# A mixture-of-experts encoder layer: router product with the other operand stationary, and the first gather in four PSUM banks

## The diff under test

The router product swaps its operands: the 36 columns of `router_w` are stationary and 128 tokens of `h2T` move, so a tile gives 36 x 128 in PSUM, in bank 4 or 5. ScalarE copies it to `logitT`, and TensorE turns it to 128 x 36 in bank 6, where VectorE reads all four tiles. The order on TensorE is now router(0), router(1), two half tiles turned, the turns of tiles 0 and 1, router(2), two half tiles turned, the turn of tile 2, router(3), the turn of tile 3. SyncE's next load waits for the last turned half tile in place of the logits.

The first gather starts when the first of two masks is there, and its four products (s, b) have a bank each, given by `first_bank`: 2 and 3 for b = 0 (s = 0, s = 1), 0 and 1 for b = 1. The products for s = 0 come first, then both for s = 1. Register loads (`first_peak`, `first_count`, `next_peak`, `pairs`) stand between and behind these products, the token numbers (`slot_tokens(0)`) ahead of the turns, and the four turns write banks 2, 3, 6 and 5. ScalarE's copies follow the same order.

```diff
@@ -260,6 +260,9 @@
         tmpT = XW[:, 1280:1408]
         es_all = XW[:, 1456:1584]
         tmp_all = XW[:, 1584:1712]
+        logitT = XW[0:NR, 2432:2944]
+        first_bank = lambda s, b: 2 + s if b == 0 else s
+        first_turn = lambda s, b: 6 - b if s else 2 + b
         gatew = sb("gatew", [P, NT, 2])
         router_w = sb("router_w", [P, KC, NR])
         router_b = sb("router_b", [P, NR])
@@ -309,8 +312,8 @@
         sort_const_ok, sort_ready, sort_turned, places_ok, sort_done, order_ok = map(
             sem, ["sort_const_ok", "sort_ready", "sort_turned", "places_ok", "sort_done", "order_ok"])
         hi2_ok, lo2_ok = map(sem, ["hi2_ok", "lo2_ok"])
-        logits_done, gexp_in, gexp_ok, chosen_ok, pos_done, table_ok = map(
-            sem, ["logits_done", "gexp_in", "gexp_ok", "chosen_ok", "pos_done", "table_ok"])
+        logitT_done, logitT_ok, logits_done, gexp_in, gexp_ok, chosen_ok, pos_done, table_ok = map(
+            sem, ["logitT_done", "logitT_ok", "logits_done", "gexp_in", "gexp_ok", "chosen_ok", "pos_done", "table_ok"])
         pick_ok, ranked_ok, idxmm_done, idx_ok, sidx_ok = map(sem, ["pick_ok", "ranked_ok", "idxmm_done", "idx_ok", "sidx_ok"])
         row_out = [sem(f"row_out{u}") for u in range(2)]
         ht_done, hidt_ok = map(sem, ["ht_done", "hidt_ok"])
@@ -450,7 +453,7 @@
             for h in range(2):
                 load_down(1, down_src[1], h)
 
-            sp.wait_ge(logits_done, NT)
+            sp.wait_ge(job_done, job_of("h2T", 7) + 1)
             sp.wait_ge(hi2_ok, NT)
             sp.wait_ge(lo2_ok, NT)
             for h in range(2):
@@ -821,14 +824,23 @@
                 act.wait_ge(h_ok, 2 * NT + t + 1)
                 nc.scalar.activation(h2_hi[:, t, :], H[:, t, :], ACT.Copy).then_inc(hi2_ok, 1)
 
+            def logit_copy(t):
+                act.wait_ge(logitT_done, t + 1)
+                nc.scalar.activation(logitT[:, P * t:P * t + P], PS[0:NR, 4 + t % 2, P * t:P * t + P], ACT.Copy).then_inc(logitT_ok, 1)
             split_h2(0)
             for i in my_jobs("h2T"):
                 if i == 4:
                     split_h2(1)
+                    logit_copy(0)
+                    logit_copy(1)
                 job_copy(job_of("h2T", i), half_tile(h2T, i),
                          PS[:, BANK[job_of("h2T", i)], :].rearrange("p (c s) -> p c s", c=4))
             split_h2(2)
+            logit_copy(2)
             split_h2(3)
+            logit_copy(3)
 
             act.wait_ge(gexp_in, 1)
             nc.scalar.activation(gexp, gexp, ACT.Exp).then_inc(gexp_ok, 1)
@@ -838,29 +850,32 @@
             act.wait_ge(table_ok, 2)
             pairs = act.value_load(n_pairs, min_val=NE // 2, max_val=NE // 2 * LEVELS)
 
-            def rows_of(s, b, count):
+            def rows_of(s, b, count, bank=None):
+                bank = 2 + s if bank is None else bank
                 act.wait_ge(rows_done[s], count)
-                nc.scalar.activation(xg(s)[:, b, :], PS[:, 2 + s, :], ACT.Copy).then_inc(rows_ok[s], 1)
-            def xgt_of(s, b, count):
+                nc.scalar.activation(xg(s)[:, b, :], PS[:, bank, :], ACT.Copy).then_inc(rows_ok[s], 1)
+            def xgt_of(s, b, count, bank=None):
+                bank = 2 + b if bank is None else bank
                 act.wait_ge(xt2_done[s], count)
                 nc.scalar.activation(pair_xgT[:, 4 * b:4 * b + 4, :, HALF * s:HALF * s + HALF],
-                                     PS[:, 2 + b, :].rearrange("p (c u s) -> p c u s", c=4, u=2), ACT.Copy).then_inc(xgt_ok[s], 1)
+                                     PS[:, bank, :].rearrange("p (c u s) -> p c u s", c=4, u=2), ACT.Copy).then_inc(xgt_ok[s], 1)
 
             first_peak = act.value_load(peakJ[:, 0:1], min_val=0, max_val=SEQ)
             for b in range(2):
-                rows_of(0, b, b + 1)
-                with act.If(first_peak > HALF):
-                    rows_of(1, b, b + 1)
-                with act.Else():
-                    act.sem_inc(rows_ok[1], 1)
-            for b in range(2):
-                xgt_of(0, b, b + 1)
+                rows_of(0, b, b + 1, first_bank(0, b))
             with act.If(first_peak > HALF):
                 for b in range(2):
-                    xgt_of(1, b, b + 1)
+                    rows_of(1, b, b + 1, first_bank(1, b))
+            with act.Else():
+                act.sem_inc(rows_ok[1], 2)
+            for b in range(2):
+                xgt_of(0, b, b + 1, first_turn(0, b))
+            with act.If(first_peak > HALF):
+                for b in range(2):
+                    xgt_of(1, b, b + 1, first_turn(1, b))
             with act.Else():
                 act.sem_inc(xgt_ok[1], 2)
 
@@ -1206,7 +1221,7 @@
             reduce = nc.vector.tensor_reduce
             dve.wait_ge(router_in, 64)
             dve.wait_ge(logits_done, NT)
-            link(tt(lg, PS[:, 4, 0:NT * NR].rearrange("p (t c) -> p t c", t=NT),
+            link(tt(lg, PS[:, 6, 0:NT * NR].rearrange("p (t c) -> p t c", t=NT),
                     router_b[:, :].unsqueeze(1).to_broadcast([P, NT, NR]), ALU.add))
             gl, el = lg[:, :, 0:NG], lg[:, :, NG:NR]
 
@@ -1690,24 +1705,33 @@
                 dense_out("xo", i, "xo1", yT_hi, aT_lo)
 
             def router(t):
+                cols = slice(P * t, P * t + P)
                 waits_evac(pe, job_of("h2T", 2 * t + 1))
                 for k in range(KC):
-                    last = nc.tensor.matmul(PS[:, 4, NR * t:NR * t + NR], h2T[:, k, P * t:P * t + P], router_w[:, k, :],
+                    last = nc.tensor.matmul(PS[0:NR, 4 + t % 2, cols], router_w[:, k, :], h2T[:, k, cols],
                                             start=(k == 0), stop=(k == KC - 1))
-                last.then_inc(logits_done, 1)
+                last.then_inc(logitT_done, 1)
+            def turn_logits(t):
+                pe.wait_ge(logitT_ok, t + 1)
+                nc.tensor.transpose(PS[:, 6, NR * t:NR * t + NR], logitT[:, P * t:P * t + P], ident[0:NR, 0:NR]).then_inc(logits_done, 1)
 
             for i in range(4):
                 transpose_h("h2T", i, 2)
             dense_out("xo", 7, "xo1", yT_hi, aT_lo)
             pe.wait_ge(router_in, 64)
             router(0)
+            router(1)
             transpose_h("h2T", 4, 2)
             transpose_h("h2T", 5, 2)
-            router(1)
+            turn_logits(0)
+            turn_logits(1)
+            router(2)
             transpose_h("h2T", 6, 2)
             transpose_h("h2T", 7, 2)
-            router(2)
+            turn_logits(2)
             router(3)
+            turn_logits(3)
 
             pe.wait_ge(consts_ok, 1)
             pe.wait_ge(chosen_ok, 1)
@@ -1719,12 +1743,12 @@
                 last = nc.tensor.matmul(PS[:, 5, P:P + NE], ones[:, :], chosen[:, t, :], start=(t == 0), stop=(t == NT - 1))
             last.then_inc(pos_done, 1)
 
-            def gather(s, b):
+            def gather(s, b, bank=None):
+                bank = 2 + s if bank is None else bank
                 for t in range(NT):
                     for part in range(2):
-                        last = nc.tensor.matmul(PS[:, 2 + s, :], picked[:, s, t, :], h2_half(part, b)[:, t, :],
+                        last = nc.tensor.matmul(PS[:, bank, :], picked[:, s, t, :], h2_half(part, b)[:, t, :],
                                                 start=(t == 0 and part == 0), stop=(t == NT - 1 and part == 1))
                 last.then_inc(rows_done[s], 1)
 
@@ -1734,10 +1758,11 @@
                     last = nc.tensor.matmul(PS[:, 7, 0:3], ranked(u)[:, t, :], numbers[:, t, :], start=(t == 0), stop=(t == NT - 1))
                 last.then_inc(idxmm_done, 1)
 
-            def turn_rows(s, b):
+            def turn_rows(s, b, bank=None):
+                bank = 2 + b if bank is None else bank
                 for c in range(4):
-                    last = nc.tensor.transpose(PS[:, 2 + b, P * c:P * c + P], xg(s)[:, b, c::4], ident[:, :])
+                    last = nc.tensor.transpose(PS[:, bank, P * c:P * c + P], xg(s)[:, b, c::4], ident[:, :])
                 last.then_inc(xt2_done[s], 1)
 
             def turn_pair_rows(count, peak):
@@ -1753,31 +1778,43 @@
                 with pe.Else():
                     pe.sem_inc(xt2_done[1], 2)
 
-            pe.wait_ge(pick_ok, 2)
+            pe.wait_ge(pick_ok, 1)
             pe.wait_ge(hi2_ok, NT)
             pe.wait_ge(lo2_ok, NT)
-            gather(0, 0)
-            pe.wait_ge(table_ok, 2)
+            for b in range(2):
+                gather(0, b, first_bank(0, b))
+            pe.wait_ge(table_ok, 1)
             first_peak = pe.value_load(peakJ[:, 0:1], min_val=0, max_val=SEQ)
             with pe.If(first_peak > HALF):
-                gather(1, 0)
+                pe.wait_ge(pick_ok, 2)
+                for b in range(2):
+                    gather(1, b, first_bank(1, b))
             with pe.Else():
-                pe.sem_inc(rows_done[1], 1)
-            pe.wait_ge(rows_ok[0], 1)
```

(31 more changed lines are left out.)

## The computation

```python
g_logits = (xt @ w_group) + b_group                      # 512 x 4
g_prob = softmax(g_logits); _, g_idx = top_k(g_logits, 1)
e_logits = ((xt @ w_router) + b_router).reshape(T, 4, 8)
e_sel = take_along_axis(e_logits, g_idx[:, :, None], axis=1)[:, 0]
top_v, top_i = top_k(e_sel, 2); top_w = softmax(top_v)
gate = ...                                               # two experts of one group for each token
for g in range(4):
    for e in range(8):
        hid = silu(xt @ w_gate[g, e]) * (xt @ w_up[g, e])
        y = y + (gate[:, g, e:e + 1] * hid) @ w_down[g, e]
h = layer_norm(ALPHA * h + y, ln3_g, ln3_b)
```

## The kernel as it stood

| what | value |
|---|---|
| time, median of 3 runs | 1028.62 us (1026.98 to 1030.6) |
| the profiled execution | 1031.38 us, span 1029.7 us |
| PE busy | 960.9 us (93%) |
| DVE busy | 434.0 us (42%) |
| ACT busy | 269.2 us (26%) |
| mean granted TensorE clock | 0.976 of full |

### Its profile

The page is one execution under the profiler, slowest core; times in us unless marked ns, Lnnn a source line. Parts: engine busy times, 40 slices in busy tenths (PEclk is TensorE's granted clock), DMA queues, the critical chain, the costliest instruction groups (busy, mean ns, idle before and its releaser), DMA issues.

```text
span 1029.7 us, 15915 instructions
## 1 busy us (share of the span) xinstructions
PE 960.9 (93%) x5116; PEld 600.2 (58%) x5117; DVE 434.0 (42%) x1116; ACT 269.2 (26%) x556; POOL 113.2 (11%) x133
## 2 busy tenths in 40 slices
PE   6989999898899998986899999999999999999986
PEld 6768888566687985776544444444444444444442
DVE  3972132675647426175243433332233332333326
ACT  4432222866541233111211111112111221111110
POOL 0600000300005000344000000000000000000001
PEclk9989999999999999995899999999999999999998
DMA  9643322212112212248069999999999999999935
GB/s 346 233 106 127 119 82 81 73 34 81 61 34 89 99 49 82 53 165 341 28 230 419 419 420 421 422 422 422 421 419 422 423 422 352 414 422 422 423 121 225
DMA packets 55758, 255.90 MB, mean 249 GB/s; under 512 B 9312, under 2 KB 11360, under 8 KB 31136
## 3 DMA queue, kind: packets, MB, share of 16 engines
q1 hardware_dynamic: 49888, 248.60, 60.4%
q0 software_dynamic: 2752, 4.20, 1.2%
q10 hardware_dynamic: 3072, 2.46, 0.8%
HBM read 248.89 MB, written 11.34 MB: 253 GB/s over the span
## 4 chain that ended last, share of the span: by engine, by line
PE 82%; DVE 9%; ACT 3%; issue 2%; POOL 1%; DMA 1%; SPq 0%; ACTq 0%; DVEq 0%; POOLq 0%
PE PS L1789 22%; PE PS L1799 12%; PE PS L1727 8%; PE PS L1427 8%; PE PS L1429 8%; PE PS L1428 7%; PE PS L1534 2%; PE PS L1740 2%; PE PS L1550 2%; DVE w_lo L966 2%; PE PS L1840 1%; PE PS L1649 1%; PE PS L1695 1%; PE PS L1417 1%; PE PS L1791 1%
## 5 line engine op out<-in xcount | busy, mean ns | idle before, releaser
L1791 PE MATMUL PS<-units,Q 128*64 128x512 f32 x560 | 247.6, 596 | 0.0
L1789 PE MATMUL PS<-units,Q 128*64 128x512 f32 x400 | 177.6, 597 | 1.7 <-issue 1.7
L1799 PE MATMUL PS<-units,Q 128*64 128x512 f32 x280 | 126.5, 596 | 5.9 <-DVE Q L1366 5.9
L1801 PE MATMUL PS<-units,Q 128*64 128x512 f32 x280 | 127.0, 598 | 0.0
L1789 PEld LDWEIGHTS PS<-units,Q 128*64 128x64 f32 x400 | 54.9, 138 | 107.9 <-issue 107.8
L1351 DVE TENSOR_TENSOR Q<-lnB,PS 64x256 f32<-64x256 f32 x70 | 26.9, 422 | 140.3 <-ACT lnB L875 140.2
L609 POOL DMA_INDIRECT y_dram<-R,sidx x32 | 29.8, 932 | 485.2 <-DVE sidx L1338 275.6
L875 ACT ACTIVATE lnB<-PS 64x256 f32<-64x256 f32 x70 | 23.1, 381 | 221.0 <-PE PS L1791 221.0
L1791 PEld LDWEIGHTS PS<-units,Q 128*64 128x64 f32 x560 | 76.9, 138 | 0.0
L1799 PEld LDWEIGHTS PS<-units,Q 128*64 128x64 f32 x280 | 35.7, 136 | 68.6 <-issue 66.6
L1427 PE MATMUL PS<-aT_hi,w_hi 128*128 128x512 f32 (+1 forms) x200 | 71.4, 357 | 0.0
(11 more groups left out here) (260 smaller groups left out, 1692.1 us busy)
## 6 DMA issues: line engine op xcount, KB each, us to landing
units<-in_w_up SPq DMA_DIRECT2D x64, 1024.0 KB, 15.8
units<-in_w_down SPq DMA_DIRECT2D x64, 1024.0 KB, 13.4
units<-in_w_gate SPq DMA_DIRECT2D x48, 1024.0 KB, 13.9
H<-in_w_gate SPq DMA_DIRECT2D x16, 1024.0 KB, 14.9
units<-in_w_in SPq DMA_DIRECT2D x4, 2048.0 KB, 8.3
units<-in_xkv SPq DMA_DIRECT2D x3, 2048.0 KB, 14.2
units<-in_w_out SPq DMA_DIRECT2D x2, 2048.0 KB, 7.6
units<-in_xq SPq DMA_DIRECT2D x2, 2048.0 KB, 8.3
```

What stands on the lines that cost most here:

```text
L1789: nc.tensor.matmul(PS[0:HALF, s, :], xgT(u)[:, k, slots], gate[:, k, :], start=(k == 0), stop=(k == KC - 1))
L1791: last = nc.tensor.matmul(PS[HALF:P, s, :], xgT(u)[:, k, slots], up_w(u)[:, k, :], start=(k == 0), stop=(k == KC - 1))
L1799: nc.tensor.matmul(PS[0:HALF, 5 + s, :], hidT(u)[:, k, slots], down_w(u)[:, k, 0:512], start=(k == 0), stop=(k == FC - 1))
L1801: last = nc.tensor.matmul(PS[HALF:P, 5 + s, :], hidT(u)[:, k, slots], down_w(u)[:, k, 512:1024], start=(k == 0), stop=(k == FC - 1))
```

## On the chip

The edit hardly moved the run time (-0.48%).

The changed kernel takes 1025.03 us (median of 8 runs, 1023.33 to 1026.03), against 1029.16 us for the kernel before in the same series (median of 8). The ratio is 0.9952, 95% interval 0.994 to 0.9964: faster by about half a per cent, within the forecast range, and 0.77 us from the forecast value.

What follows compares the result with a forecast made beforehand. The prediction took a serial chain of TensorE, a copy, VectorE and TensorE before the first expert product as the bound; +1.0 - 0.65 - 2.3 - 0.9 gave about -2.9 us, so 1025.8 us, range 1021.5 to 1029.5.

Steps and rivals of the forecast that it cites:

- What passes to the end: From the first expert product (502.64 us) on: time won or lost ahead of it should reach the end nearly whole.
- The router product saves no TensorE time by itself: Router stage: a record costs about the same at the halved clock, 0.215 us before, 0.22 us with 128 moving columns.
- The price of the router part, +1.0 us: Router stage: four turns and two copy round trips add 2.9 us, a full clock could save 3 us; taken as +1.
- The first mask, -0.65 us: Start of gathering: waiting for one mask of two starts it half of 1.29 us earlier, -0.65 us.
- Turns and loads, -2.3 us: Before the first expert product: turning during the last copy hides 0.78 us, early loads most of 1.69 us; about -2.3.
- The clock in the first expert products, -0.9 us: First expert products: the shorter lull may keep the clock, which averaged 0.69 over two microseconds; counted as -0.9 us.

Runs made afterwards that it cites:

- the gathering part alone: The changed kernel with the router product put back to that of before, the rest of the diff kept: 1025.2 us, ratio 0.9959.
- the router part alone: The kernel before with swapped router operands, copies, turns, new order and SyncE's wait, but its own gathers and register loads: 1029.11 us, ratio 0.9993.

## Looking back

### Why the prediction held in its sum and missed in its steps

**The main cause.** The change makes the kernel faster by about 4 us of 1029 (ratio 0.9952, 0.994 to 0.9964) because of the gathering stage: with the gathering part alone the kernel took 1025.2 us beside 1029.79 us for the kernel before (ratio 0.9959), and with the router part alone 1029.11 us (0.9993, not clear of noise). The stretch from the last gathering product to the first expert product fell from 5.58 to 2.46 us in the traces. Behind the shorter lull the first expert products ran at the full clock of 2.4 GHz instead of 1.2 GHz, which took another 1.7 us off the stretch to the first down product (19.34 to 17.67 us). The first part is shown by separate runs too (below); the second is shown in the profiled execution of each kernel, and the medians hold only part of it.

**What passes to the end.** The prediction said that whatever is won up to the first expert product passes nearly whole. It does: from the first down product to the end of the span it is 507.7 us before and 508.1 us after, and 507.7 to 508.0 us in all six experiments.

**The router product saves no TensorE time by itself: right.** At the full clock one tile's 16 records took 1.95 us with 36 columns moving and take 1.91 to 1.94 us with 128 moving. At that clock the mean weight load fell from 191 ns (128 columns, the first tile before) to 113 ns (36 columns, the first two tiles after), and it did not matter. A likely reading, not tested, is that before a product waited for the load of 128 weight columns, and now for its own 128 moving columns. The Trainium skill, TensorE: Matmul & The Clock Gate, section LDWEIGHTS, says the same of the load: it goes by the number of stationary columns and not by the rows. The trace agrees in direction, with 191 and 113 ns; the load fell by less than its columns did.

**The price of the router part, +1.0 us: the wrong size, and an item was missing.** It was set between +2.9 us for four turns and two copies and -3 us for a full clock in the last two tiles, and these two terms alone do not give +1.0. The turns were priced as two records each at the halved clock, 0.44 us; a turn leaves one record, and at the full clock two took 0.31 us and one 0.25 us. With the router part alone the logits were read 1.45 us earlier than before (13.92 against 15.37 us from the first router product). What was missed is on another engine: ScalarE now rounds two tiles of `H` later, GpSimd's differences from them run until 479.40 us where they had ended at 477.33 us, and VectorE's first operation with two operands in SBUF, which needs 0.19 us, then takes 1.17 us and ends at 479.44 us. With the rounding moved ahead that operation took 0.17 us and the kernel 1022.05 us (ratio 0.9925). In the changed kernel's own profile the clock also fell inside the router stage, so one tile took 2.53 us rather than 1.91, and the whole stretch to the counts was 0.61 us longer than before; in the three other kernels with the same router product it did not fall there, and with the router part alone the stretch was 0.47 us shorter than before. The +1.0 us is therefore not what this part does: alone it is between -1.7 and +0.3 us by its interval. A full clock in that stage was worth little: with the router part alone the mean granted clock rose from 0.975 to 0.984, and the time stayed, as the stage waits for copies.

**The first mask, -0.65 us: right.** From the counts to the first gathering product it is 1.92 us, 2.52 before.

**Turns and loads, -2.3 us: the mechanism was right, the size too small.** It measured -3.12 us. With the register loads alone moved in the kernel before, 1.76 us went from this stretch; with them put back in the changed kernel it was 1.05 us longer, and still 2.07 us shorter than before. Those 2 us are the rest of the new order: the token numbers and the turns of the first half run while the last copy is made, and no turn waits for a bank (0.21 us before). The prediction had counted only the wait of 0.78 us for that.

**The clock in the first expert products, -0.9 us: half of what the profile shows.** It was taken as a likely part of the whole and came whole in the profile, -1.67 us. With nine unread products put into the lulls of the kernel before, the stretch ahead of the first expert product stayed at 5.55 us and the stretch behind it fell from 19.34 to 17.64 us: in that execution it was the lull that cost the clock. In the profiles it did not halve when that stretch was 3.82, 3.51 or 2.46 us, and did when it was 5.58 or 5.50 us without filling. This agrees with the sentence in the Trainium skill, TensorE: Matmul & The Clock Gate, section What's actually happening, that "the default state is throttled, and activity releases the throttle". Because of this the parts don't add in the profiles: the loads moved alone kept the clock (1026.66 us, ratio 0.9976), and so did the new order with the loads put back (1025.35 us, ratio 0.996). The other executions speak for less: with the lulls filled the median fell by 0.7 us, and the mean granted clock was 0.9762 over 12 executions beside 0.9761 over 23 of the kernel before, where 1.7 us each time would make 0.0017.

**The sum.** Forecast 2.9 us below 1028.62 us, measured 4.1 us in medians and 4.85 us in spans less the drift ahead of the stage. The value of 1025.8 us lay only 0.77 us above the measured one, which is in part luck: the kernel before measured 0.54 us more in this series than the 1028.62 us that the forecast started from. The chance given to a gain of over 0.3% (0.42) was too small: by the profiles both terms of the gathering stage, turns with loads and clock, were set too low, by 0.8 us each. The stretch of the gathering products (9.51 to 9.10 us) is no gain of the change: it was 9.63 us with the gathering part alone and goes with how soon the clock came back. What stays open: the traces show some 1 us more than the medians, for the whole change, for the filled lulls and for the loads moved alone; each kernel has one profile, and how often the clock falls at the same place in other executions isn't shown.

### What to carry to other kernels

Where a short stage hands over from one kind of product to another, read the idle time of TensorE at full length, register loads and waits for copies included: closing it pays once for the gap and may pay again in the clock of the dense products behind it (here 3.1 and 1.7 us in the profiled executions), and closing part of it may keep the clock already. Give each of the last small results a bank of its own and let loads of registers stand behind queued products, so the queue has work while its sequencer waits. When a copy on a third engine is put ahead of other work there, look at what that work feeds: an operation of VectorE at six times its usual length, ending with one of GpSimd, is a sign that the two stand in each other's way, and it was worth about 1 us here.

### What the runs showed of the hardware that was not expected

A VectorE operation with two operands in SBUF that started beside a tensor operation of GpSimd ended as if it had run only behind it. In the changed kernel, one of 0.19 us took 1.17 us and ended at 479.44 us, GpSimd's at 479.40 us. The kernel before has it too: an operation of 1.28 us that starts during GpSimd's takes 3.32 us, and 453.78 us, when GpSimd's ends, plus its own 1.28 us is 455.06 us, close to its end at 454.86 us.

```profile
451.41 2.37 POOL L568 TENSOR_TENSOR h_lo<-H,h_hi 128x1024 fp32r<-128x1024 f32 x1
...
451.54 3.32 DVE L953 SCALAR_TENSOR_TENSOR H<-H,rstd,lnB 128x1024 f32<-128x1024 f32 x1 [0.83 <-POOL rstd L542]
```

In the changed kernel the two operations ahead of the long one run beside the same work of GpSimd at their usual length: a sum with one operand in PSUM and one in SBUF (0.31 us) and a reduction with one operand (0.17 us). So it goes with a second operand in SBUF. The Trainium skill, GPSIMD Engine Reference, section 1. Specifications, has this contention "with DVE instructions in a 2-port perf mode or with two SBUF inputs"; these rows agree for two inputs.

Neither the clock's fall nor its return is regular. Four kernels share the same router products: in the changed kernel one tile ran at the halved clock (2.53 us), and in the other three none did (1.91 us for that tile). In the gathers, which are dense from their first product, the halved clock lasted until about 3.5 us after the first product in the changed kernel with the high halves of `H` rounded earlier, and until about 5.9 us in the changed kernel with the register loads put back, though TensorE did nearly the same ahead of it in both. The stretch of the gathering products was 8.84 us in the first and 9.88 us in the second, with the same products.
